# A modulation product with stationary weights, its pieces placed ahead of layer 0 and between the steps of a recurrence

## The chip, the cores and the metric

The kernel runs on one core of a Trainium2 chip. The metric is the device time of one execution, in microseconds (us). TensorE is called PE here, with its weight loads (PEld) shown beside its matmuls; VectorE is DVE, ScalarE is ACT, GpSimd is POOL, and SyncE (SP) issues most of the DMAs. SBUF is the working memory, PSUM the memory that PE writes its results to, in 8 banks.

## What is computed

One step of a two-layer trunk over 128 context tokens and 512 latent tokens, of width 1024. The change concerns the modulation vectors, of which every layer has six for each of two token groups. They depend on the conditioning vector alone, not on the tokens:

```python
def modulation(cvec, w_mod_l, b_mod_l):          # w_mod_l is 1024 x 6144
    m = jax.nn.silu(cvec) @ w_mod_l + b_mod_l
    return [t[:, None, :] for t in jnp.split(m, 6, axis=-1)]

for l in range(DEPTH):                           # DEPTH = 2
    sh1, sc1, g1, sh2, sc2, g2 = modulation(cvec, P['w_mod'][l], P['b_mod'][l])
    x, ctx_l = mixing_sublayer(x, l, sh1, sc1, g1, P, cache)
    x = channel_sublayer(x, l, sh2, sc2, g2, P)
```

`mixing_sublayer` is a normalisation that uses `sh1` and `sc1`, one input projection, three head groups one after the other (HGRN, latent attention, RWKV) and an output projection that ends with `g1`. HGRN and RWKV are recurrences, which the kernel computes in chunks. `channel_sublayer` uses the other three vectors; it is a dense SwiGLU in layer 0 and eight experts in layer 1.

## The kernel before

**Weights.** All large weights lie in one stream in HBM, cut in pairs of tiles of 1 MB (128 partitions x 2048 f32). SP loads them in the order of use into a ring of `RING` = 4 pairs: pair n is loaded when pair n - 4 has been used (`pair_used`). Each layer has 24 modulation pairs (`MOD_PAIRS`) and 12 pairs of the input projection. In the order before, the 24 of layer 0 come first, then the 12, then the 24 of layer 1.

**Modulation of layer 0** is a loop ahead of everything (`modulation` on PE, line 462 and after, with `mod_products` at 471). For each pair, PE makes 8 f32 matmuls: stationary is one piece of the conditioning vector (128x2), moving are 256 columns of weights. The result is a row of 2x256. ACT copies it to SBUF (`mod_rows`), PE turns it (`mod_turn`, line 479) and releases the pair by a small dummy matmul (`pair_is_used`, line 434), and ACT copies the turned 4 columns to `mod_raw`. When all 24 are there, DVE adds the bias and folds in the norm weights (`modulation` on DVE, L1480 and L1485). PE then makes the sums of the first norm (`norm_sums`, L508), which waits for ACT's squares (L1104), and ACT takes those up only after the loop.

**Modulation of layer 1** is done within RWKV of layer 0. RWKV doubles its chunks in 5 levels for each set of chunks (`RW_SETS`) and each of two directions; in each of the first 24 levels there is one modulation pair (`mod_group`): half of its matmuls stand between the level's products P (L815) and N (L827, L828), the other half after N, then `mod_finish` follows after the next level's P. Layer 1's RWKV has the same levels with no modulation among them.

**HGRN** has 8 steps with 5 groups each (`hgrn` on PE, L596 for step 0, L600 for the other 7). A group is 4 or 8 f32 matmuls over 64 partitions, with 128 stationary columns. DVE merges each group's result into `att` (L1614, L1616) and prepares the next steps (L1600 to L1605). After the steps PE turns the keys (L563), ACT copies them, PE makes the state updates (L619) and DVE chains them (L1626, L1631).

In the trace every f32 matmul of the code is two weight loads and two matmuls, so a count of x16 stands for 8 calls.

Of the kernel before, what the change touches and what calls it, by code (L numbers as in the profile page):

```python
# [28 lines left out]
ALU = mybir.AluOpType  # L29
# [3 lines left out]
P = 128  # L33
D = 1024
KD = D // P
# [20 lines left out]
RING = 4  # L56
# [29 lines left out]
FIRST = {(s, l): sum(n for _, _, n in STAGES[:i]) for i, (s, l, _) in enumerate(STAGES)}  # L86
PAIRS = sum(n for _, _, n in STAGES) - FFN_PAIRS[1]
# [69 lines left out]
for _d in range(2):  # L157
# [7 lines left out]
    **{n: 16 for n in ("sw_in", "hg_out", "ckv_out", "kpe_out", "rw_out")},  # L165
# [35 lines left out]
def build(nc, stream, const_d, vec_d, sw_d, x_d, c_d, y_d, ckv_d, kpe_d, hg_d, rw_d):  # L201
    with ExitStack() as ctx:
# [13 lines left out]
        modv = sb("modv", 96)  # L216
# [5 lines left out]
        fin = sb("fin", 256)  # L222
# [32 lines left out]

        mod_row = W[0:2, 48 * T:48 * T + 256]
        mod_raw = W[:, 48 * T + 512:48 * T + 608]

        def mod_group(l, d, pair, lev):

            g = (3 * d + RW_SETS.index(pair)) * 5 + lev
            return g if l == 0 and g < MOD_PAIRS else -1
# [55 lines left out]

        def halves(ap):
            return ap.rearrange("p (a b) -> p a b", a=2)  # L320
# [26 lines left out]
        def _(sp):  # L347
# [3 lines left out]
            for n in range(RING):  # L351
                load(n, n)
            groups = (PAIRS - RING) // RING
            with sp.Fori(0, groups) as i:
                for j in range(RING):

                    sp.wait_ge(pair_used, i * RING + (j + 1))
                    load(j, i * RING + (RING + j))
            for n in range(RING + groups * RING, PAIRS):
                sp.wait_ge(pair_used, n - RING + 1)  # L360
                load(n % RING, n)
            sp.wait_ge(pair_used, PAIRS)
            sp.wait_ge(S("rt_owner"), at("rt_owner", 0, 1))
            first = FIRST["ffn", 1]
# [20 lines left out]
            for l in range(DEPTH):  # L385
                for name in ("hg_out", "ckv_out", "kpe_out", "rw_out"):
                    sp.wait_ge(S(name), at(name, l, 16))
# [3 lines left out]
        def _(pool):  # L391
            for l in range(DEPTH):

                pool.wait_ge(S("ml_kp"), at("ml_kp", l, 1))
                kp = W[64:96, 50 * T:50 * T + KEYS]
                nc.gpsimd.tensor_copy(ml_k[64:96], kp[:, None, :].to_broadcast([32, MH, KEYS])
                                      ).then_inc(S("ml_kpe"), 1)
                if l == 0:
                    zero = W[:, 50 * T:50 * T + D]
                    pool.wait_ge(S("n_x"), at("n_x", 0, KD))  # L400
                    nc.gpsimd.memset(zero, 0.0).then_inc(S("zero"), 1)
                    pool.wait_ge(S("zero"), 1)
                    for b in range(BLOCKS):
                        nc.gpsimd.dma_start(xs_d[b * P:(b + 1) * P, :], zero).then_inc(S("xs_zero"), 16)
# [20 lines left out]
        def _(pe):  # L425
# [39 lines left out]
            def mod_products(n, bank, ks, groups=0):  # L465

                for k in ks:
                    if k == 0:
                        take(n, groups)
                    base = (n % RING) * PAIR + k * 256  # L470
                    last = mm(ps[0:2, bank, 0:256], cs[:, 2 * k:2 * k + 2], ring[:, base:base + 256],  # L471
                              start=(k == 0), stop=(k == KD - 1))
                if KD - 1 in ks:
                    last.then_inc(S("mod_row"), 1)

            def mod_turn(bank, row):

                for j in range(2):
                    last = pe.transpose(ps[:, bank, 256 + 2 * j:258 + 2 * j], row[:, j * P:(j + 1) * P], ident[0:2, 0:2])
                last.then_inc(S("mod_col"), 1)  # L480

            def modulation():

                pe.wait_ge(S("cs_ok"), 1)
                pe.wait_ge(S("const_in"), 16)

                def turn(i, j):
                    pe.wait_ge(S("mod_cp"), i * RING + (j + 1))
                    pair_is_used(4 + j)
                    mod_turn(4 + j, mod_row)  # L490

                with pe.Fori(0, MOD_PAIRS // RING) as i:
                    for j in range(RING):

                        pe.wait_ge(S("mod_out"), i * RING + (j - 1)) if j > 1 else None
                        mod_products(j, 4 + j, range(KD // 2), groups=i)
                        if j:
                            turn(i, j - 1)
                        mod_products(j, 4 + j, range(KD // 2, KD), groups=i)
                    turn(i, RING - 1)  # L500
# [74 lines left out]
            def hgrn(l):  # L575
# [3 lines left out]
                for step in range(8):  # L579
                    m = 1 << (step - 1) if step else 0  # L580
                    for c in range(NT):
# [20 lines left out]
                        last.then_inc(S("hg_s"), 1)  # L602
                pe.wait_ge(S("hg_qk"), at("hg_qk", l, 16))
# [4 lines left out]
                def update(d, c):  # L608
                    i = NT * d + c
                    return (6, 7, 0)[i // 4], i % 4 * P  # L610
# [127 lines left out]
            def rwkv(l):  # L738
# [9 lines left out]
                def mod_finish(g):  # L748
                    pe.wait_ge(S("mod_cp"), MOD_PAIRS + g + 1)
                    pair_is_used()  # L750
                    mod_turn(7, mod_row)
                    pe.wait_ge(S("mod_out"), MOD_PAIRS + g + 1)

# [16 lines left out]
                for d in range(2):  # L770
# [13 lines left out]
                    for pair in RW_SETS:  # L784
# [23 lines left out]
                        for lev in range(5):  # L808
                            g = mod_group(l, d, pair, lev)
# [7 lines left out]
                            if lev and mod_group(l, d, pair, lev - 1) >= 0:  # L817
                                mod_finish(mod_group(l, d, pair, lev - 1))
                            if g >= 0:
                                mod_products(FIRST["mod", 1] + g, 7, range(KD // 2))  # L820
# [9 lines left out]
                            if g >= 0:  # L830
                                mod_products(FIRST["mod", 1] + g, 7, range(KD // 2, KD))
                        if g >= 0:
                            mod_finish(g)
# [262 lines left out]
        def _(sc):  # L1096
# [33 lines left out]
            def norm(l, w):  # L1130
# [19 lines left out]
                if pre:  # L1150
                    if w == 0:
                        sc.wait_ge(S("mod_ok"), at("mod_ok", l, 1))
                    for k in range(KD):
                        sc.wait_ge(S("n_h"), at("n_h", l, w // 2 * KD + k + 1))
                        for g, (a, b) in enumerate(GROUPS):
# [3 lines left out]
                                       bias=modv[:, cb:cb + 1], scale=modv[:, ca:ca + 1])  # L1159
# [35 lines left out]
            def mla(l):  # L1195
                if l == 0:
                    for r in (0, 32, 96):
# [7 lines left out]
                for h in range(MH):  # L1205
# [3 lines left out]
                    copy(ml_q[0:QK, h, 0:SEQ], ps[0:QK, 2 * u + 1, 0:SEQ]).then_inc(S("ml_qa"), 1)  # L1209
                    if h % 2:  # L1210
# [36 lines left out]

            def rwkv(l):
# [18 lines left out]
                for d in range(2):  # L1267
                    if d:
                        sc.wait_ge(S("rw_yf"), at("rw_yf", l, NT))
# [16 lines left out]
                    for pair in RW_SETS:  # L1286
# [5 lines left out]
                        for lev in range(5):  # L1292
                            g = mod_group(l, d, pair, lev)
                            if g >= 0:
                                mod_rows(7, MOD_PAIRS + g)
                                sc.wait_ge(S("mod_col"), MOD_PAIRS + g + 1)
                                copy(mod_raw[:, 4 * g:4 * g + 4], ps[:, 7, 256:260]).then_inc(S("mod_out"), 1)
# [72 lines left out]
            def mod_rows(bank, g, more=0):  # L1370
                sc.wait_ge(S("mod_row"), more + (g + 1))
                copy(mod_row, ps[0:2, bank, 0:256]).then_inc(S("mod_cp"), 1)

            for l in range(DEPTH):
                if l == 0:
                    sc.dma_start(cs[:], c_d).then_inc(S("c_in"), 16)
                    sc.dma_start(vec[:], vec_d).then_inc(S("vec_in"), 16)
                    sc.dma_start(const[:], const_d).then_inc(S("const_in"), 16)
                    sc.dma_start(x[:], x_d).then_inc(S("x_in"), 16)
                    sc.dma_start(sw[:], sw_d[0]).then_inc(S("sw_in"), 16)  # L1380
# [5 lines left out]
                    with sc.Fori(0, MOD_PAIRS // RING) as i:  # L1386
                        for j in range(RING):
                            mod_rows(4 + j, j, i * RING)
                            sc.wait_ge(S("mod_col"), i * RING + (j + 1))
                            copy(W[:, bass.ds(i * (4 * RING) + (48 * T + 512 + 4 * j), 4)], ps[:, 4 + j, 256:260]  # L1390
                                 ).then_inc(S("mod_out"), 1)
# [4 lines left out]
                sc.dma_start(hg_d[l], fin[:]).then_inc(S("hg_out"), 16)  # L1396
                mla(l)
                rwkv(l)
                sc.wait_ge(S("rw_fin"), at("rw_fin", l, 2))
                sc.dma_start(rw_d[l], fin[:]).then_inc(S("rw_out"), 16)  # L1400
# [16 lines left out]
                n0, s0 = FIRST["ffn", l], split0[l] + IN_PAIRS + OUT_PAIRS  # L1417
# [26 lines left out]
        def _(ve):  # L1444
# [8 lines left out]
            def setup():  # L1453
# [16 lines left out]
                ve.wait_ge(S("const_in"), 16)  # L1470
# [4 lines left out]
            def modulation(l):  # L1475

                ve.wait_ge(S("mod_out"), (l + 1) * MOD_PAIRS)
                ve.drain()
                bc = lambda ap: ap[:, :, None].to_broadcast([P, ap.shape[1], 2])
                tt(modv[:].rearrange("p (a b) -> p a b", b=2), mod_raw.rearrange("p (a b) -> p a b", b=2),  # L1480
                   bc(V(l, V_BMOD, 48)), ALU.add)
                ve.drain()
                for chunk, nw, one in ((1, 0, 1.0), (2, 1, 0.0), (4, 2, 1.0), (5, 3, 0.0)):
# [764 lines left out]
```

## Time and profile before

| | |
|---|---|
| three runs | 3764.18, 3765.82, 3779.22 us (median 3765.82) |
| the profiled execution | 3764.5 us, span of its instructions 3762.9 us |
| PE / PEld busy | 3156.9 / 2642.5 us (84% / 70%) |
| DVE / ACT / POOL busy | 1665.8 / 1006.4 / 40.5 us |
| chain that ended last, by engine | PE 81%, DVE 10%, ACT 4%, DMA 1% |
| mean granted PE clock | 0.853 of 2.4 GHz |

The profile is of one execution. PE is the engine that the chain follows nearly all the way, so the question at each place is how long PE's own work is there and at which of its two clocks (1.2 or 2.4 GHz, shown as 0.50 and 1.00) it runs. A matmul's end is modelled, so durations of a run of matmuls are best taken from start to start.

### The profile page before, as it was taken

What the parts mean: (1) busy time and instruction counts of PE and PEld (TensorE: products, weight loads), DVE (VectorE), ACT (ScalarE), POOL (GpSimd) and SP (SyncE); (2) the same over time, 40 slices, a digit from 0 to 9 for tenths busy, and PEclk for the clock granted to TensorE, in tenths of its full rate; (3) what the DMA queues carried; (4) which work ended last, traced back from release to release, by engine and by line L of the source; (5) the groups of instructions that cost most, each with busy time, mean ns of one, the idle gap of its engine ahead of it and who ended that gap; (6) DMA issues with size and microseconds to landing.
All of it is one profiled execution on the core that took longest, in us unless ns stands there. A gap on an engine that the chain in (4) does not pass through costs nothing.

```text
span 3762.9 us, 45313 instructions
## 1 busy us (share of the span) xinstructions
PE 3156.9 (84%) x19387; PEld 2642.5 (70%) x19387; DVE 1665.8 (44%) x2334; ACT 1006.4 (27%) x1294; POOL 40.5 (1%) x44
## 2 busy tenths in 40 slices
PE   8798897688688869999969889667687838999995
PEld 3598766466566869997669866556576826888884
DVE  0225445423433252210051635553443347888886
ACT  1311143100100231110031104310100226777773
POOL 0000000000000010000000000000000010000001
PEclk9897588887887889999989659877686968999997
DMA  7311000121010131211101000000000019999995
GB/s 301 109 68 45 2 2 1 38 75 57 34 68 1 72 129 67 78 67 63 61 34 68 34 3 1 1 1 1 1 1 1 2 58 365 400 395 398 393 391 209
DMA packets 63076, 385.02 MB, mean 102 GB/s; under 512 B 6640, under 2 KB 12720, under 8 KB 21808
## 3 DMA queue, kind: packets, MB, share of 16 engines
q1 hardware_dynamic: 53296, 343.95, 23.9%
q0 software_dynamic: 5328, 19.40, 1.3%
q10 hardware_dynamic: 4272, 19.06, 1.2%
q8 instruction: 138, 2.26, 0.2%
q14 instruction: 42, 0.34, 0.0%
HBM read 356.01 MB, written 26.38 MB: 102 GB/s over the span
## 4 chain that ended last, share of the span: by engine, by line
PE 81%; DVE 10%; ACT 4%; DVEq 2%; issue 1%; DMA 1%; POOL 0%; ACTq 0%; SPq 0%; POOLq 0%
PE ps L448 13%; PE ps L1032 10%; PE ps L452 6%; PE ps L958 5%; PE ps L1036 5%; PE ps L471 5%; PE ps L600 3%; PE ps L815 3%; PE ps L828 3%; PE ps L827 2%; PE ps L696 2%; PE ps L707 2%; PE ps L518 1%; PE ps L508 1%; PE ps L862 1%
## 5 line engine op out<-in xcount | busy, mean ns | idle before, releaser
L1100 ACT ACTIVATE work<-ps 128x512 f32<-128x512 f32 (+9 forms) x499 | 204.1, 442 | 1511.5 <-PE ps L845 325.2
L448 PE MATMUL ps<-work_r,work_r 128*128 128x320 f32 x3328 | 519.5, 314 | 84.7 <-DVE work_r L1501 84.7
L448 PEld LDWEIGHTS ps<-work_r,work_r 128*128 128x128 f32 x3328 | 500.9, 192 | 86.6 <-ACT work_r L1100 44.3
L1032 PE MATMUL ps<-hi_r,sw_r 128*128 128x512 f32 x1632 | 396.0, 395 | 17.2 <-ACT hi_r L1100 10.4
L1032 PEld LDWEIGHTS ps<-hi_r,sw_r 128*128 128x128 f32 x1632 | 308.2, 191 | 81.6 <-issue 18.2
L452 PE MATMUL ps<-work_r,work_r 128*128 128x320 f32 x1664 | 260.9, 309 | 0.0
L2000 DVE TENSOR_TENSOR raw_r<-ring,hi_r 128x2048 fp32r<-128x2048 f32 x104 | 233.6, 2289 | 39.2 <-ACT hi_r L1100 39.2
L452 PEld LDWEIGHTS ps<-work_r,work_r 128*128 128x128 f32 x1664 | 248.3, 188 | 0.0
L2000 DVE TENSOR_TENSOR raw_r<-work,hi_r 128x2048 fp32r<-128x2048 f32 x100 | 224.7, 2289 | 33.3 <-ACT hi_r L1100 33.2
L1100 ACT ACTIVATE hi_r<-ring 128x2048 fp32r<-128x2048 f32 x104 | 193.4, 1909 | 69.3 <-PE ps L1036 54.0
L1100 ACT ACTIVATE hi_r<-work 128x2048 fp32r<-128x2048 f32 x100 | 186.2, 1910 | 66.1 <-PE ps L1036 63.5
L1036 PE MATMUL ps<-raw_r,sw_r 128*128 128x512 f32 x816 | 201.8, 389 | 0.0
L471 PE MATMUL ps<-ring,cs 128*2 128x256 f32 x768 | 182.9, 387 | 21.1 <-DMA const<-const_d 16.1
L1100 ACT ACTIVATE work_r<-ring 128x1024 fp32r<-128x1024 f32 x108 | 113.5, 1055 | 297.2 <-PE ps L452 272.6
L958 PE MATMUL ps<-work,ring 128*128 128x320 f32 x704 | 192.0, 434 | 0.8 <-DVEq L1450 0.8
L815 PE MATMUL ps<-work 128*128 128x128 f32 x800 | 124.5, 311 | 79.3 <-DVE work L1822 54.2
L815 PEld LDWEIGHTS ps<-work 128*128 128x128 f32 x800 | 111.0, 218 | 96.5 <-DVE work L1822 56.9
L1036 PEld LDWEIGHTS ps<-raw_r,sw_r 128*128 128x128 f32 x816 | 153.2, 188 | 31.8
L958 PEld LDWEIGHTS ps<-work,ring 128*128 128x128 f32 x704 | 132.9, 190 | 54.9 <-DVEq L1450 0.9
L828 PE MATMUL ps<-work 128*128 128x128 f32 x800 | 156.6, 294 | 2.6 <-DVE work L1827 2.4
L827 PE MATMUL ps<-work 128*128 128x128 f32 x640 | 138.2, 301 | 9.4 <-DVE work L1827 9.4
L1496 DVE TENSOR_TENSOR work_r<-ring,work_r 128x1024 fp32r<-128x1024 f32 x108 | 127.6, 1220 | 28.2 <-ACT work_r L1100 24.9
(319 smaller groups left out, 4278.7 us busy)
## 6 DMA issues: line engine op xcount, KB each, us to landing
ring<-stream_d SPq DMA_DIRECT2D x217, 1024.0 KB, 6.0
work<-stream_d SPq DMA_DIRECT2D x100, 1024.0 KB, 8.4
moe_x<-work POOLq DMA_DIRECT2D x17, 512.0 KB, 4.8
work<-moe_x SPq DMA_DIRECT2D x17, 512.0 KB, 10.1
moe_y<-work ACTq DMA_DIRECT2D x17, 512.0 KB, 8.1
sw<-sw_d ACTq DMA_DIRECT2D x2, 2336.0 KB, 18.4
x<-x_in ACTq DMA_DIRECT2D x1, 2560.0 KB, 22.1
y<-x SPq DMA_DIRECT2D x5, 512.0 KB, 3.5
```

Of the source, the lines that this page charges most:

```text
L448: mm(out, stat(hi, k), mov(x_, k, i), start=(k == 0 and x_ == 0), stop=False)
L452: last = mm(out, stat(lo, k), mov(0, k, i), start=False, stop=(k == KD - 1))
L471: last = mm(ps[0:2, bank, 0:256], cs[:, 2 * k:2 * k + 2], ring[:, base:base + 256], start=(k == 0), stop=(k == KD - 1))
L815: last = mm(ps[:, RW_BANK[c % 2], i * P:(i + 1) * P], lt[:, i], tt[:, i], start=True, stop=True)
L827: mm(ps[:, b + 1, i * P:(i + 1) * P], uu[:, c, i], pp[:, i], start=True, stop=True)
L828: last = mm(ps[:, b + 2, i * P:(i + 1) * P], pp[:, i], uu[:, c, i], start=True, stop=True)
L958: last = mm(ps[:, 2 * u + hf, 0:HALF], ring[:, base:base + P], slot(16 + k)[:, hf * HALF:(hf + 1) * HALF], start=(k == 0), stop=(k == KF - 1))
L1032: mm(ps[:, bank, :], a[:, k * P:(k + 1) * P], moving(w_, k), start=(k == 0 and a is hi), stop=False)
L1036: last = mm(ps[:, bank, :], hi[:, k * P:(k + 1) * P], moving(w_, k), start=False, stop=(k == KD - 1))
L1100: return act(dst, src, ACT.Copy)
L1496: tt(part(u, 1), ring[:, base:base + KD * P], part(u, 0).bitcast(F32), ALU.subtract).then_inc(w_lo[u], 1)
L2000: tt(raw_lo(n), raw(n), w_high(n).bitcast(F32), ALU.subtract).then_inc(S("e_lo"), 1)
```

## The change

The product is turned round: a 128x128 tile of modulation weights is stationary, and the conditioning vector (2 columns) is moving. The result then comes out by feature, 2 columns for each of 96 tiles, all of them in PSUM bank 7, so that the row, its copies and its turning go away. A pair (`mod_piece`) is now 16 f32 matmuls of 128x128 by 2 columns, and the last of them releases the pair. The first 8 pairs of layer 0 (`MOD_HEAD`), which hold the first norm's shift and scale, stay ahead of layer 0. The other 16 and the 24 of layer 1 follow one by one after each of the 40 groups of layer 0's HGRN. DVE makes `modv` in two portions. The levels of RWKV lose their modulation work.

With it go: loads of the stream in a list instead of a loop; `const` loaded in two parts and `sw` after the first norm; the HGRN final state kept in a work slot (`hg_final`) instead of `fin`, HGRN's updates in banks 6, 0, 1, and the two halves of RWKV's final state written one after the other from ACT, with waits of POOL, ACT and DVE that guard the reuse.

```diff
+LOADS = [("mod", 0, 0, MOD_HEAD), ("in", 0, 0, IN_PAIRS), ("mod", 0, MOD_HEAD, MOD_PAIRS), ("mod", 1, 0, MOD_PAIRS),
+         ("out", 0, 0, OUT_PAIRS), ("ffn", 0, 0, FFN_PAIRS[0]), ("in", 1, 0, IN_PAIRS), ("out", 1, 0, OUT_PAIRS)]
+ORDER = [AT[s, l] + i for s, l, a, b in LOADS for i in range(a, b)]
+MOD_REST = [(0, i) for i in range(MOD_HEAD, MOD_PAIRS)] + [(1, i) for i in range(MOD_PAIRS)]
...
@@ SP
-            for n in range(RING):
-                load(n, n)
-            groups = (PAIRS - RING) // RING
-            with sp.Fori(0, groups) as i:
...
+            for n in range(PAIRS):
+                if n >= RING:
+                    sp.wait_ge(pair_used, n - RING + 1)
+                load(n % RING, ORDER[n])
@@ POOL
+                pool.wait_ge(S("hg_out"), at("hg_out", l, 16))
@@ PE
-            def mod_products(n, bank, ks, groups=0):
...
-                    last = mm(ps[0:2, bank, 0:256], cs[:, 2 * k:2 * k + 2], ring[:, base:base + 256],
-                              start=(k == 0), stop=(k == KD - 1))
...
+            def mod_piece(n, l, i, last_one=False):
+
+                take(n)
+                for u in range(2):
+                    for k in range(KD):
+                        base, col = (n % RING) * PAIR + k * 256 + u * P, 96 * l + 4 * i + 2 * u
+                        last = mm(ps[:, 7, col:col + 2], ring[:, base:base + P], cs[:, 2 * k:2 * k + 2],
+                                  start=(k == 0), stop=(k == KD - 1))
...
+                last.then_inc(pair_used, 1)
...
                 pe.wait_ge(S("cs_ok"), 1)
+                for i in range(MOD_HEAD):
+                    mod_piece(FIRST["mod", 0] + i, 0, i, i == MOD_HEAD - 1)
                 pe.wait_ge(S("const_in"), 16)
...
                         last.then_inc(S("hg_s"), 1)
+                        if l == 0:
+                            mod_piece(FIRST["in", 0] + IN_PAIRS + n, *MOD_REST[n], last_one=(n == len(MOD_REST) - 1))
...
-                            if g >= 0:
-                                mod_products(FIRST["mod", 1] + g, 7, range(KD // 2))
...
@@ ACT
                     sc.dma_start(cs[:], c_d).then_inc(S("c_in"), 16)
+                    sc.dma_start(const[:, 0:C_LEV], const_d[:, 0:C_LEV]).then_inc(S("const_in"), 16)
+                    sc.dma_start(x[:], x_d).then_inc(S("x_in"), 16)
                     sc.dma_start(vec[:], vec_d).then_inc(S("vec_in"), 16)
-                    sc.dma_start(const[:], const_d).then_inc(S("const_in"), 16)
-                    sc.dma_start(x[:], x_d).then_inc(S("x_in"), 16)
-                    sc.dma_start(sw[:], sw_d[0]).then_inc(S("sw_in"), 16)
+                    sc.dma_start(const[:, C_LEV:], const_d[:, C_LEV:]).then_inc(S("level_in"), 16)
...
-                    with sc.Fori(0, MOD_PAIRS // RING) as i:
-                        for j in range(RING):
-                            mod_rows(4 + j, j, i * RING)
...
                 norm(l, 0)
+                if l == 0:
+                    sc.dma_start(sw[:], sw_d[0]).then_inc(S("sw_in"), 16)
...
+            def final_state(l, d):
+                sc.wait_ge(S("rw_fin"), at("rw_fin", l, d + 1))
+                sc.dma_start(rw_d[l][:, d * P:(d + 1) * P], fin[:]).then_inc(S("rw_out"), 16)
@@ DVE
+            def modulation(first, count):
...
+                for i in range(first, first + count):
+                    l, chunk = divmod(i, 6)
+                    m = modv[:, i * 16:i * 16 + 16].rearrange("p (a b) -> p a b", b=2)
+                    tt(m, ps[:, 7, i * 16:i * 16 + 16].rearrange("p (a b) -> p a b", b=2), bc(V(l, V_BMOD + chunk * KD, KD)), ALU.add)
...
+                if l == 0:
+                    ve.wait_ge(S("mod_mm"), 2)
+                    modulation(2, 10)
                 for d in range(2):
                     ve.wait_ge(S("hg_u"), at("hg_u", l, d + 1))
```

## Rows read from the trace of the kernel before

**Rows 1.** The profile page: the span, and the ring's loads: KB each, median us to landing.
```profile
span 3762.9 us, 45313 instructions
...
ring<-stream_d SPq DMA_DIRECT2D x217, 1024.0 KB, 6.0
```

**Rows 2.** Stretches: PE, PEld, DVE, ACT, POOL busy; clock; DMA share; GB/s.
```profile
0.01:16.00 15.99, 0.00 (x0) 0.00 (x0) 1.33 (x11) 2.99 (x4) 0.20 (x4) 1.00 0.89 359
16.00:119.50 103.50, 100.67 (x480) 42.86 (x480) 0.07 (x1) 12.92 (x47) 0.00 (x0) 1.00 0.76 280
335.10:405.10 70.00, 64.81 (x600) 64.33 (x600) 60.78 (x128) 0.00 (x0) 0.00 (x0) 0.50 0.00 1
343.00:403.00 60.00, 59.83 (x562) 59.64 (x559) 51.19 (x113) 0.00 (x0) 0.00 (x0) 0.50 0.01 2
```

**Rows 3.** In order of time, the start to layer 0's projection: start, duration, what.
```profile
5.96 0.22 ACT L1382 ACTIVATE cs<-cs 128x16 f32<-128x16 f32 x1 [1.15 <-DMA cs<-c_in]
...
120.78 8.88 PE L508 MATMUL ps<-work,const 128*128 128x320 f32 x32 [1.08 <-ACT work L1104]
...
151.31 6.48 PE L448 MATMUL ps<-work_r,work_r 128*128 128x320 f32 x32 [21.65 <-DVE work_r L1501]
```

**Rows 4.** The ring tile up to 130 us: landing of its 28 loads.
```profile
DMA to landing us min/median/max: 4.7/4.8/22.0
```

**Rows 5.** Groups by line, 300 to 460 us: HGRN's step groups on PE.
```profile
L600 PE MATMUL ps<-work 64*128 64x64 f32 x560 | 60.0, 416 | 0.0
L596 PE MATMUL ps<-work 64*128 64x128 f32 x40 | 5.0, 433 | 10.6 <-DVE work L1579 7.7 <-DVE work L1614 2.9
```

**Rows 6.** In order of time: matmuls of 128x128 by 2 columns.
```profile
465.74 0.56 PE L644 MATMUL ps<-const,work 128*128 128x2 f32 x2 [5.79 <-DVE work L1655]
...
471.71 0.57 PE L646 MATMUL ps<-const,work 128*128 128x2 f32 x2
...
2927.53 2.45 PE L527 MATMUL ps<-const,work 128*128 128x2 f32 x20 [3.22 <-DVE work L1903]
```

**Rows 7.** Stretches around these matmuls, columns as in rows 2.
```profile
463.00:464.50 1.50, 0.00 (x0) 0.00 (x0) 1.43 (x2) 0.00 (x0) 0.00 (x0) 1.00 0.00 0
...
466.00:467.50 1.50, 1.50 (x9) 1.50 (x8) 1.18 (x2) 0.00 (x0) 0.00 (x0) 0.50 0.00 0
...
2927.50:2929.00 1.50, 1.48 (x14) 1.48 (x14) 0.00 (x0) 0.00 (x0) 0.00 (x0) 1.00 0.06 11
```

**Rows 8.** Stretches of RWKV, layer 0 then layer 1, and the sums of five each.
```profile
706.24:893.05 186.81, 167.82 (x1019) 116.60 (x1019) 58.50 (x93) 12.62 (x43) 0.00 (x0) 0.87 0.24 85
893.05:989.87 96.82, 63.95 (x649) 51.69 (x649) 45.90 (x95) 12.47 (x15) 0.00 (x0) 0.71 0.00 1
989.87:1163.66 173.79, 146.50 (x898) 109.91 (x898) 58.40 (x93) 9.38 (x32) 0.00 (x0) 0.84 0.15 55
sum 566.34, PE 449.36 PEld 334.75 DVE 213.37 ACT 49.50 POOL 0.00; mean PE 89.87 PEld 66.95 DVE 42.67 ACT 9.90 POOL 0.00
...
2481.17:2621.34 140.17, 111.77 (x718) 98.75 (x718) 57.78 (x93) 4.44 (x13) 0.00 (x0) 0.77 0.00 1
2621.34:2725.16 103.82, 72.22 (x649) 57.37 (x649) 45.99 (x95) 12.58 (x15) 0.00 (x0) 0.62 0.00 1
2725.16:2863.79 138.63, 110.58 (x719) 98.13 (x719) 57.77 (x93) 4.47 (x14) 0.00 (x0) 0.80 0.00 1
sum 491.44, PE 365.58 PEld 310.75 DVE 212.11 ACT 36.52 POOL 0.00; mean PE 73.12 PEld 62.15 DVE 42.42 ACT 7.30 POOL 0.00
```

**Rows 9.** The chain that ended last: L448 of layer 0's output projection.
```profile
1248.19 7.45 PE ps L448 x32
1257.99 4.69 PE ps L448 x32
```

**Rows 10.** In order of time: what follows HGRN's steps.
```profile
405.14 4.53 PE L563 MATMUL ps<-const,work 128*128 128x128 f32 x20 [2.31 <-DVE work L1601]
...
411.51 0.29 DVE L1626 COPY fin<-ps 128x128 f32<-128x128 f32 x1 [6.10 <-PE ps L619]
```

More of the change, by code:

```diff
@@ L254, in build @@
         w_lo = [S("w_lo", u) for u in range(2)]
[L256 to L262, printed above, removed]
         def slot(i, n=1):
@@ L349, in load @@
                 sp.dma_start(ring[:, j * PAIR:(j + 1) * PAIR], stream[n]).then_inc(pair_in[j], 16)
-            for n in range(RING):
-                load(n, n)
-            groups = (PAIRS - RING) // RING
-            with sp.Fori(0, groups) as i:
-                for j in range(RING):
[L357 to L361, printed above, removed]
+            for n in range(PAIRS):
+                if n >= RING:
+                    sp.wait_ge(pair_used, n - RING + 1)
+                load(n % RING, ORDER[n])
             sp.wait_ge(pair_used, PAIRS)
             sp.wait_ge(S("rt_owner"), at("rt_owner", 0, 1))
-            first = FIRST["ffn", 1]
+            first = AT["ffn", 1]
             owner = [sp.value_load(owner_i[:, b:b + 1], min_val=0, max_val=(NE - 1) * EXP_PAIRS) for b in range(BLOCKS)]
@@ L463, in gemm_pair @@
                 pair_is_used()
-            def mod_products(n, bank, ks, groups=0):
[L467 to L470, printed above, removed]
-                    last = mm(ps[0:2, bank, 0:256], cs[:, 2 * k:2 * k + 2], ring[:, base:base + 256],
-                              start=(k == 0), stop=(k == KD - 1))
[L473 to L480, printed above, removed]
+            def mod_piece(n, l, i, last_one=False):
[5 more added lines that the diff above has]
+                                  start=(k == 0), stop=(k == KD - 1))
+                if last_one:
+                    last.then_inc(S("mod_mm"), 1)
+                    last = mm(ps[:, 6, 508:510], ring[:, base:base + P], cs[:, 0:2], start=True, stop=True)
+                last.then_inc(pair_used, 1)
             def modulation():
                 pe.wait_ge(S("cs_ok"), 1)
+                for i in range(MOD_HEAD):
+                    mod_piece(FIRST["mod", 0] + i, 0, i, i == MOD_HEAD - 1)
                 pe.wait_ge(S("const_in"), 16)
[L487 to L500, printed above, removed]
             def norm_sums(l, w):
@@ L1473, in setup @@
                 ve.drain()
-            def modulation(l):
-                ve.wait_ge(S("mod_out"), (l + 1) * MOD_PAIRS)
-                ve.drain()
[L1479 to L1483, printed above, removed]
-                    m = modv[:, chunk * 16:chunk * 16 + 16].rearrange("p (a b) -> p a b", b=2)
-                    stt(m, m, one, bc(V(l, V_NW + nw * KD, KD)), ALU.add, ALU.mult)
-                done("mod_ok", l)
+            def modulation(first, count):
+                bc = lambda ap: ap[:, :, None].to_broadcast([P, ap.shape[1], 2])
+                for i in range(first, first + count):
+                    l, chunk = divmod(i, 6)
+                    m = modv[:, i * 16:i * 16 + 16].rearrange("p (a b) -> p a b", b=2)
+                    tt(m, ps[:, 7, i * 16:i * 16 + 16].rearrange("p (a b) -> p a b", b=2), bc(V(l, V_BMOD + chunk * KD, KD)), ALU.add)
+                ve.drain()
+                for i in range(first, first + count):
+                    l, chunk = divmod(i, 6)
+                    m = modv[:, i * 16:i * 16 + 16].rearrange("p (a b) -> p a b", b=2)
+                    if chunk % 3:
+                        nw = {1: 0, 2: 1, 4: 2, 5: 3}[chunk]
+                        stt(m, m, 1.0 if chunk % 3 == 1 else 0.0, bc(V(l, V_NW + nw * KD, KD)), ALU.add, ALU.mult)
+                done("mod_ok")
             def split_pair(n, s, more=0):
@@ L1525, in norm @@
                         xs = x[:, k * T + a:k * T + b]
-                        last = stt(xs, slot(F0 + k)[:, a:b], modv[:, col:col + 1], xs, ALU.mult, ALU.add)
+                        last = stt(xs, slot(F0 + k)[:, a:b], modv[:, 96 * l + col:96 * l + col + 1], xs, ALU.mult, ALU.add)
                     last.then_inc(S("n_x"), 1)
@@ L2070, in _ @@
             for l in range(DEPTH):
-                modulation(l)
+                if l == 0:
+                    ve.wait_ge(S("mod_mm"), 1)
+                    modulation(0, 2)
                 norm(l, 0)
+                if l == 0:
+                    level_setup()
                 projection(l)
```

74 lines of the change are left out of this document (29 added, 45 removed).

## The prediction

> **What bounds the kernel now.** The profiled execution took 3764.5 us, its span is 3762.9 us [rows 1], and the median of the three runs, 3765.82 us, is 1.3 us above it. I make the sum against the profiled execution and add that 1.3 at the end. I read the shares of the chain first: 81% of it is PE, so time comes or goes where PE's own queue gets shorter or longer. Then I read three stretches that the change touches.
>
> At the start PE waits for 16 us and then works 103.5 us through the 24 pairs of layer 0, 4.3 us a pair, at the full clock [rows 2]. The first norm's sums start at 120.78 us and the projection at 151.31 us [rows 3]: nothing of layer 0 overlaps the loop.
>
> HGRN's steps take 70.0 us, with PE busy for 64.8 of them and DVE for 60.8; from 343 to 403 us PE is busy for 59.8 of 60 us, all of it at a granted clock of 0.50 [rows 2]. So PE has about 5 us of idle time there in which to hide anything.
>
> In RWKV of layer 0, two stretches hold the levels with modulation pairs; the same stretches of layer 1 have none. They are 186.81 and 173.79 us against 140.17 and 138.63 us [rows 8]. This is the change's own experiment on that part, already in the trace.
>
> **Price of one new piece.** A piece is 16 calls of 128x128 by 2 columns, and this very form is in the trace: at L644 to L646 fifteen calls run back to back, and from the first to the last start are 471.71 - 465.74 = 5.97 us for 14 of them, 426 ns a call [rows 6]. The clock there fell from 1.00 to 0.50 as they began and stayed at 0.50 [rows 7]. So a piece is 16 x 426 ns = 6.82 us at that clock. At the full clock ten calls of L527 took 2.45 us [rows 6, 7], 245 ns each with the last one's end in it, so a piece is 3.92 us at most; half of 6.82, 3.41 us, is the other end. The old pair was 4.3 us, so turning the product round is a gain only at the full clock.
>
> Which clock will the pieces have? Between the steps of HGRN they stand among L600's matmuls, which kept PE busy for 60 us on end and had 0.50 throughout [rows 2]; the two-column matmuls by themselves also had 0.50, after an idle stretch that had shown 1.00 [rows 7]. I see no row where either kind brought the clock up, and take 0.50.
>
> The Trainium skill ("TensorE: Matmul & The Clock Gate", section on LDWEIGHTS) gives a weight load as its columns divided by 1.2, in ns, whatever the clock, which is 107 ns for 128 columns. By that a piece of 32 loads would be an estimated 3.4 us at either clock, and the sum below would come out 24 us under the time before. The 426 ns for a call of two loads at 0.50 speak against it here.
>
> **Front, removed and moved.** The conditioning vector is ready at 6.2 us [rows 3]. Each load of the ring's first 28 landed between 4.7 and 22.0 us after its issue [rows 4], so the first pair can be there then. Eight pieces at 6.82 us end at 60.8 us. At the full clock the loads would set the end instead: 8.4 MB of weights and 4.6 MB of x, const and vec at the 359 GB/s of the first 16 us [rows 2] take 36 us, and with a last piece the end is 39.7 us. The clock stood at 1.00 through the idle 16 us [rows 2], so I give the first piece 3.4 us and the other seven 6.82 us, which ends at 57.3, and say 58 because an early load may come late by a fraction. ACT's squares are long done by then, since ACT no longer sits in the loop. Norm sums take 8.9 us at the full clock [rows 3]; starting at 0.50 I add 2.8 us, which is what 32 calls' records lost at the output projection's start, 7.45 against 4.69 us [rows 9]. Then the 21.65 us to the projection as before [rows 3]. It starts at 58 + 8.9 + 2.8 + 21.65 = 91.3 instead of 151.3 us: **-60 us** (bounds -57 with all pieces at half clock, -81 with all at full).
>
> **HGRN, added.** 40 pieces x 6.82 = 273 us, and the groups' own 60.0 + 5.0 us [rows 5], which PE now does one after the other: 338 us instead of 70.0. **+268 us.** DVE needs at most 61 us for its part and falls off the path; between two of its deadlines now lie whole pieces. Loads: each pair is asked for when a slot is free, four ahead, and needed 8.4 us after the one before; a load takes 6.0 us in the median [rows 1], so I cost them at nothing. If that cover failed, a piece would wait a part of 6 us. The wait for the ring ahead of each piece has no row of its own: between nothing, as at L600 whose waits leave no gaps in 60 us [rows 5], and 0.4 us. I take nothing; 40 x 0.4 = 16 us goes to the upper end. DVE's 18 small instructions of the second `modulation` come when the last piece ends, while DVE would wait 411.51 - 405.14 = 6.4 us for the turned keys and updates [rows 10]; at some 0.3 us each they fit, and they would cost at most 5 us uncovered.
>
> **RWKV, removed.** Layer 0 gets layer 1's instruction stream. The whole stage was 566.34 us (661.17 to 1227.51) against 491.44 us (2436.09 to 2927.53): **-74.9 us** [rows 8]. The level stretches alone would give 46.6 + 35.2 = 81.8; the other 7 are the stretch between the two directions, 96.82 against 103.82 us, where the clock was 0.71 against 0.62 [rows 8]. I take the whole stage, since levels without modulation lead into that stretch in both cases, and keep 81.8 as a bound.
>
> **The rest at nothing.** SP's list of loads waits for the same counts as its loop. `sw` is issued from ACT's queue at about 90 us and needed only after the projection. POOL's and ACT's waits for the HGRN state's store, and DVE's for RWKV's first half, stand tens of us behind the stores; on ACT the wait for RWKV's state stands ahead of a wait that ends later. DVE's level masks and a second `modulation` in layer 1's start are under 1 us either way.
>
> **Sum.** -60 + 268 - 75 = +133 us; 3764.5 + 133 + 1.3 = **3899 us**. The saving of 135 us would just pay for 40 pieces of 3.5 us; above that price the kernel is slower.
>
> **Rivals.** *The pieces raise the clock* (faster). PE would then be busy at 1.00 through HGRN: pieces of 3.41 to 3.92 us, groups at 32.5 instead of 65 us, so 169 to 189 us for the steps, +99 to +119; the front -81; RWKV -75. That is 3709 to 3729 us. For it: the clock was 1.00 during the old loop [rows 2]. Against it: that loop had 256 moving columns, and both kinds that will alternate here ran at 0.50. It decides against my sign where a piece is below 3.5 us, so nearly all pieces would need the full clock. Chance 0.06.
>
> *A weight load costs the same at both clocks* (faster, a little). Pieces of 3.41 us between groups at 0.50: 136 + 65 - 70 = +131; front -81; RWKV -75: 3741 us. The fifteen calls at 426 ns are against it [rows 6]. Chance 0.03.
>
> *The front keeps the full clock, HGRN doesn't.* 3764.5 - 81 + 268 - 75 + 1.3 = 3878 us: still slower, inside my range. Chance 0.15, counted within the forecast.
>
> *The pieces wait for the ring or for each other* by 0.4 us each: 3915 us, also inside. *Half of the pieces at each clock*: some 3830 us or less, slower or about the same: 0.03.
>
> **How the numbers follow.** Forecast with its two variants 0.88, the full clock 0.06, the constant load price 0.03, mixed clocks 0.03. Low end: front -81, RWKV -82, and one or two pieces at the full clock after the projection, 3764.5 + 1.3 + 268 - 163 - 5 = 3866. High end: front -57, RWKV -75, gaps of 16, 3764.5 + 1.3 + 268 + 16 - 132 = 3918. The range 3866 to 3918 leaves out the two faster rivals and the mixed one, 0.12, and a little beyond its ends. A measurement of this kernel can tell about 0.5% (19 us) from no change: slower by more 0.89, within 0.02, faster by more 0.09.
>
> **What would show it.** In the profile after: a granted clock of 0.50 through layer 0's HGRN and a run of two-column matmuls of 6.8 us between groups; steps of 338 us; DVE waiting for PE there; layer 0's RWKV within a few us of layer 1's; the projection starting near 91 us. It is wrong if the clock there is 1.00, or if a call takes much less than 426 ns at 0.50, as it might where accumulating calls in a row overlap in a way that L644's don't.

## The result, and the profile after

The changed kernel takes 3910.26 us in the median of four runs (3907.13 to 3919.66), the kernel before 3766.39 us in the same comparison: a ratio of 1.038, with a 95% interval of 1.035 to 1.041. The prediction was 3899 us in 3866 to 3918. The profiled execution after has a span of 3911.0 us, 148.1 us more than the span of before [rows 1].

First the stretches of the changed kernel, with the columns of [rows 2]: the eight pieces at the front, the projection, HGRN's steps, the middle of these steps, and then from the steps' end to RWKV, layer 0's RWKV, and all that follows it.

```profile
6.64:61.42 54.78, 54.78 (x257) 54.78 (x258) 1.09 (x8) 7.74 (x11) 0.00 (x0) 1.00 0.67 267
95.02:278.67 183.65, 173.59 (x1200) 173.45 (x1201) 42.96 (x56) 38.16 (x41) 0.00 (x0) 0.98 0.22 81
278.67:630.17 351.50, 351.50 (x1883) 345.64 (x1884) 63.04 (x135) 0.00 (x0) 0.00 (x0) 0.50 0.34 117
340.00:600.00 260.00, 260.00 (x1406) 256.12 (x1406) 45.85 (x101) 0.00 (x0) 0.00 (x0) 0.50 0.34 119
...
630.17:887.81 257.64, 211.38 (x1194) 163.16 (x1194) 116.11 (x267) 83.83 (x178) 5.30 (x1) 0.77 0.02 6
887.81:1375.91 488.10, 362.68 (x2758) 308.31 (x2759) 211.97 (x381) 36.52 (x59) 0.00 (x0) 0.74 0.00 1
1375.91:3910.90 2534.99, 2147.71 (x12643) 1855.31 (x12643) 1213.40 (x1479) 796.73 (x881) 36.57 (x39) 0.87 0.32 122
```

Set against the same landmarks of before [rows 2, 3, 8, 10], this says where the 148.1 us came from:

| stretch | before, us | after, us | difference | predicted |
|---|---|---|---|---|
| start to the projection's first matmul | 151.31 | 95.02 | -56.3 | -60 |
| projection to HGRN's steps | 183.8 | 183.65 | -0.1 | 0 |
| HGRN's steps | 70.0 | 351.5 | +281.5 | +268 |
| steps' end to RWKV | 256.1 | 257.6 | +1.6 | 0 |
| RWKV, layer 0 | 566.3 | 488.1 | -78.2 | -75 |
| the rest | 2535.4 | 2535.0 | -0.4 | 0 |

In HGRN's steps PE is busy for 351.50 of 351.50 us at a granted clock of 0.50. DVE's 63.04 us are about what they were (60.78 in [rows 2]); it now waits for PE. No load is late: in the trace's list of waits PE waits for no pair of the ring between 278.67 and 630.17 us. The same stretch by groups (line, engine, operation, shapes, count, busy time, mean ns, idle before it) and, below it, in order of time (start, duration, what):

```profile
L467 PE MATMUL ps<-cs,ring 128*128 128x2 f32 x1280 | 279.4, 353 | 0.0
L579 PE MATMUL ps<-work 64*128 64x64 f32 x560 | 71.1, 426 | 0.0
L575 PE MATMUL ps<-work 64*128 64x128 f32 x40 | 6.1, 458 | 7.7 <-DVE work L1542 7.7
...
329.88 6.99 PE L467 MATMUL ps<-cs,ring 128*128 128x2 f32 x32
336.80 2.04 PE L579 MATMUL ps<-work 64*128 64x64 f32 x16
338.76 6.99 PE L467 MATMUL ps<-cs,ring 128*128 128x2 f32 x32
345.68 2.04 PE L579 MATMUL ps<-work 64*128 64x64 f32 x16
```

L467 is the piece (32 records are its 16 calls), L579 and L575 the groups that were L600 and L596 [rows 5]. Whole pieces and groups take turns. From a piece's start to the group's it is 336.80 - 329.88 = 6.92 us, and on to the next piece 1.96 us, 8.88 together.

The end of the steps, in order of time, with idle time before and its releaser in brackets:

```profile
622.75 6.99 PE L467 MATMUL ps<-cs,ring 128*128 128x2 f32 x32
...
629.78 0.91 DVE L1443 TENSOR_TENSOR modv<-ps,vec 128x16 f32<-128x16 f32 x10 [4.55 <-PE ps L467]
...
630.03 4.31 PE L542 MATMUL ps<-const,work 128*128 128x128 f32 x20
...
630.76 0.69 DVE L1450 SCALAR_TENSOR_TENSOR modv<-modv,vec 128x16 f32<-128x16 f32 x7
...
635.70 0.29 DVE L1592 COPY work<-ps 128x128 f32<-128x128 f32 x1 [4.26 <-PE ps L600]
```

DVE's second modulation is over by 631.5 us, under the turning of the keys (L542), and DVE is idle another 4.26 us until PE's updates are there. It costs nothing, as said.

### The profile page after: what moved, and what is told of

Its sections match the earlier page's. It is cut to its first block, busy times and chain, and to the rows that moved or that the text cites. A ratio compares the mean times of both kernels' runs of the same rounds, so it can differ in the third digit from the quotient of the medians.

```text
span 3911.0 us, 45901 instructions
## 1 busy us (share of the span) xinstructions
PE 3313.6 (85%) x19967; PEld 2908.5 (74%) x19967; DVE 1666.2 (43%) x2344; ACT 980.1 (25%) x1198; POOL 42.1 (1%) x44
## 4 chain that ended last, share of the span: by engine, by line
PE 82%; DVE 10%; ACT 3%; DVEq 2%; issue 1%; DMA 1%; POOL 0%; ACTq 0%; SPq 0%; POOLq 0%
PE ps L444 13%; PE ps L998 10%; PE ps L467 8%; PE ps L448 6%; PE ps L924 5%; PE ps L1002 5%; PE ps L579 3%; PE ps L798 3%; PE ps L789 2%; PE ps L797 2%; PE ps L677 2%; PE ps L688 2%; PE ps L487 1%; PE ps L497 1%; PE ps L828 1%
## 5 line engine op out<-in xcount | busy, mean ns | idle before, releaser
L1066 ACT ACTIVATE work<-ps 128x512 f32<-128x512 f32 (+7 forms) x403 | 177.9, 482 | 1625.3 <-PE ps L811 494.7
L467 PE MATMUL ps<-cs,ring 128*128 128x2 f32 x1536 | 334.2, 353 | 6.6 <-ACT cs L1346 6.6
L467 PEld LDWEIGHTS ps<-cs,ring 128*128 128x128 f32 x1536 | 330.6, 332 | 11.9 <-ACT cs L1346 6.6
L448 PE MATMUL ps<-work_r,work_r 128*128 128x320 f32 x1664 | 260.9, 309 | 0.0
L448 PEld LDWEIGHTS ps<-work_r,work_r 128*128 128x128 f32 x1664 | 248.3, 188 | 0.0
L789 PE MATMUL ps<-work 128*128 128x128 f32 x800 | 126.7, 311 | 92.4 <-DVE work L1788 53.9
L798 PE MATMUL ps<-work 128*128 128x128 f32 x800 | 163.3, 304 | 3.1 <-DVE work L1793 3.1
L1579 DVE COPY_PREDICATED work<-work,ps 128x512 f32<-128x512 uint32 x70 | 49.4, 724 | 263.9 <-PE ps L579 263.0
```

The costliest lines, as they stand in the source:

```text
L448: last = mm(out, stat(lo, k), mov(0, k, i), start=False, stop=(k == KD - 1))
L467: last = mm(ps[:, 7, col:col + 2], ring[:, base:base + P], cs[:, 2 * k:2 * k + 2], start=(k == 0), stop=(k == KD - 1))
L789: last = mm(ps[:, RW_BANK[c % 2], i * P:(i + 1) * P], lt[:, i], tt[:, i], start=True, stop=True)
L798: last = mm(ps[:, b + 2, i * P:(i + 1) * P], pp[:, i], uu[:, c, i], start=True, stop=True)
L1066: return act(dst, src, ACT.Copy)
```

## Experiments

The theory to be tested is that of the prediction: PE works through 16 calls a piece one after the other, each with two weight loads of 128 columns, and at the clock of 0.50 that the stretch has, a call takes 426 ns, whoever stands beside it. Rivals: the pieces wait for the ring or for each other; the place between 64-row groups is what holds the clock down; RWKV, where the 24 pieces of layer 1 were, would hide them. The kernel before stood at 3773.31 us in the comparison of the first four runs and at 3775.85 us in that of the last three.

**Wider calls.** Each call writes 128 columns, the same two 64 times, with the weight loads, the place and the result unchanged.

```diff
-  last = mm(ps[:, 7, col:col + 2], ring[:, base:base + P], cs[:, 2 * k:2 * k + 2],
+  last = mm(ps[:, 7, col:col + 128].rearrange("p (a b) -> p a b", b=2), ring[:, base:base + P],
+            cs[:, None, 2 * k:2 * k + 2].to_broadcast([P, 64, 2]),
```

> The change with one edit: each of the 16 calls of a piece has 128 moving columns instead of 2, the two of the conditioning vector 64 times over; the surplus columns fall on places of the bank that later pieces overwrite or nobody reads. Theory A (the piece is 32 weight loads, and costs 6.9 us because runs of two-column matmuls leave the clock at half): calls with 128 columns ran at the full clock in RWKV's levels, so the clock goes to 1.00 in HGRN and at the front, a piece falls from 6.9 to 3.4 to 3.9 us, a group with its hand-over from 1.96 to about 1.1, the steps from 351 to 180 to 205 us, and the time from 3910 to 3725 to 3765 us, although PE does 64 times the columns. Theory B (a piece is slow for another reason: its weights come fresh from the ring, or sixteen calls accumulate one after the other in one place of one bank): more columns can't help; pieces stay at 6.9 us or grow, and the time is 3910 us or more.

Measured: 3743.36 us, a ratio of 0.991 to before (0.989 to 0.994): 0.9% faster than the kernel before, which is clear of the noise but small, and 4% faster than the changed kernel. The front's pieces, the steps and the middle of them as stretches, and two pieces and groups in order of time:

```profile
6.20:44.06 37.86, 33.32 (x256) 32.94 (x257) 1.08 (x8) 7.77 (x11) 0.00 (x0) 0.95 0.95 380
260.69:454.41 193.72, 193.72 (x1883) 185.92 (x1884) 62.94 (x131) 0.00 (x0) 0.00 (x0) 0.99 0.61 212
300.00:450.00 150.00, 150.00 (x1484) 144.22 (x1484) 47.12 (x103) 0.00 (x0) 0.00 (x0) 1.00 0.63 218
...
333.96 3.84 PE L467 MATMUL ps<-cs,ring 128*128 128x128 f32 x32
337.72 1.16 PE L580 MATMUL ps<-work 64*128 64x64 f32 x16
338.81 3.84 PE L467 MATMUL ps<-cs,ring 128*128 128x128 f32 x32
```

With 64 times the columns a piece takes 3.76 us in place of 6.92 and a group 1.09 in place of 1.96. The clock reads 1.00 in place of 0.50. The same loads of the same ring and the same accumulation run in little more than half the time, so neither the ring nor a wait of fixed length sets the price; it goes with the clock. The sum of this run goes the same way as the prediction's: the projection starts at 74.71 us (-76.6), the steps cost +123.7, RWKV -65.5, the other stretches -2.1 together, which makes -20.5 us, its span of 3742.4 against 3762.9.

**Wider, but not as wide.** The same with 64 columns, 32 copies of the two.

```diff
+  last = mm(ps[:, 7, col:col + 64].rearrange("p (a b) -> p a b", b=2), ring[:, base:base + P],
+            cs[:, None, 2 * k:2 * k + 2].to_broadcast([P, 32, 2]),
```

> As the kernel with 128 moving columns, with 64 of them. Theory A: the nearest rows with 64 columns, HGRN's groups and RWKV's chain, ran at half clock, so I expect the clock to stay at 0.50 in HGRN, pieces at 6.8 to 6.9 us and a time of 3905 to 3915 us; if it goes to 1.00 all the same, pieces of 3.4 us and about 3720 us. Theory B: 3910 us or more with any number of columns.

Measured: 3914.33 us, of one execution.

```profile
300.00:600.00 300.00, 300.00 (x1597) 291.90 (x1597) 49.11 (x105) 0.00 (x0) 0.00 (x0) 0.50 0.35 117
...
332.11 7.09 PE L467 MATMUL ps<-cs,ring 128*128 128x64 f32 x32
339.13 2.03 PE L580 MATMUL ps<-work 64*128 64x64 f32 x16
```

The clock is 0.50, and a piece takes 7.02 us, as with two columns within 0.1. The 62 further columns add 0.1 us to a piece, and PEld is busy for 291.90 of 300 us: at both widths the weight loads set the pace, and the columns are all but hidden behind them.

**The old form at the new place.** The 40 pieces between the groups, but with the vector's two columns stationary and 256 weight columns moving. The eight pieces of the front keep the new form.

```diff
...
-  base, col = (n % RING) * PAIR + k * 256 + u * P, 96 * l + 4 * i + 2 * u
-  last = mm(ps[:, 7, col:col + 2], ring[:, base:base + P], cs[:, 2 * k:2 * k + 2],
+  last = mm(ps[0:2, 6, 0:256], cs[:, 2 * k:2 * k + 2], ring[:, base + k * 256:base + k * 256 + 256],
```

> Place and form taken apart: the 40 pieces stand between HGRN's step groups as in the changed kernel, but in the form of the kernel before (the conditioning vector's two columns stationary, 256 weight columns moving, 8 calls a pair). Their sums are not turned or used, so the layers' later modulation is left out of the result; one matmul fills bank 7 in their place. Theory A (the two-column form holds the clock at half; neither the place nor the groups do): granted clock 1.00 in the steps, a pair at 3.4 to 3.7 us, groups at about 33 us, steps 170 to 195 us against 351.5, the whole 3725 to 3765 us. Rival (the place does it: 64-row groups in between hold the clock at 0.50 whatever stands among them): clock 0.50, a pair of 8 calls at some 7.2 us, steps about 350 us, the whole 3900 to 3915 us.

Measured: 3737.74 us, of one execution. (It leaves out the turning of the rows, so it is no finished rival of the wide form.)

```profile
278.03:463.51 185.48, 185.48 (x1244) 90.68 (x1245) 62.86 (x132) 0.00 (x0) 0.00 (x0) 0.99 0.62 221
...
334.67 3.62 PE L476 MATMUL ps<-ring,cs 128*2 128x256 f32 x16
338.22 1.16 PE L588 MATMUL ps<-work 64*128 64x64 f32 x16
```

Steps of 185.5 us with the clock at 0.99: the place among the 64-row groups does not hold the clock down. In the form of the kernel before, 40 pieces in HGRN cost 185.5 - 70.0 = 115.5 us without their turning, not 281.5. The difference is the form's.

**The move taken back.** Layer 1's 24 pieces, in the two-column form, in the levels of layer 0's RWKV where they were, now each whole behind the level's products P; 16 pieces stay in HGRN. One more matmul fills layer 1's place in bank 7 ahead of them.

```diff
-  if l == 0:
+  if l == 0 and n < 16:
       mod_piece(FIRST["in", 0] + IN_PAIRS + n, ...)
...
+  g = (3 * d + RW_SETS.index(pair)) * 5 + lev
+  if l == 0 and g < MOD_PAIRS:
+      mod_piece(FIRST["mod", 1] + g, 1, g)
```

> The move taken apart from the form: 24 of the 40 two-column pieces (layer 1's) stand where the kernel before had them, in the levels of layer 0's RWKV; 16 stay between HGRN's groups. Layer 1's sums are made but not used. HGRN's steps should be 40 groups and 16 pieces, 60 + 5 + 16 x 7.16 = 180 us at a clock of 0.50, 172 us less than in the changed kernel. Theory A (each two-column piece costs 16 x 426 ns wherever the clock is half, 3.4 us where it is full, and nothing hides it in RWKV): the levels grow by 24 x 3.4 = 82 us if the clock in them stays where it is and by up to 24 x 6.8 = 164 us where it falls, so the whole is 3819 to 3902 us. Rival (RWKV's levels have idle PE time that takes the pieces in): RWKV about 490 us, the whole 3740 us.

Measured: 3891.08 us, of one execution. HGRN's steps, then RWKV, as stretches:

```profile
280.35:462.98 182.63, 180.33 (x1117) 177.32 (x1117) 61.57 (x128) 0.00 (x0) 0.00 (x0) 0.50 0.27 93
718.93:1357.09 638.16, 515.18 (x3526) 463.03 (x3526) 211.90 (x381) 36.54 (x59) 0.00 (x0) 0.69 0.12 40
```

The steps lose 351.5 - 182.6 = 168.9 us, 7.0 a piece, and RWKV gains 638.2 - 488.1 = 150.1 us, 6.3 a piece. That is near the upper end of what was expected. PE's idle time in the stage is 123.0 us against 125.4 in the changed kernel, so RWKV hides next to nothing of them; its clock falls from 0.74 to 0.69. The old form's pairs had cost 78.2 / 24 = 3.3 us each there. Taking the move of 24 pieces back is worth 19 us of the 144; the form in which they are computed costs about as much at either place.

The same trace has the piece at both clocks. Two of the 24 pieces and then all of them within the stage (PE and PEld busy with the pieces alone; clock; DMA share; GB/s):

```profile
795.66:799.15 3.49, 3.49 (x32) 3.49 (x32) 1.00 0.00 0
927.90:934.59 6.69, 6.69 (x32) 6.69 (x32) 0.50 0.00 0
718.93:1357.09 638.16, 119.25 (x768) 120.66 (x768) 0.69 0.12 40
```

Between RWKV's calls of 128 columns, five pieces ran at 1.00 throughout and took 3.49 us, eight at 0.50 took 6.69, and the others lie between. So the same two-column piece takes little more than half as long where the clock is full. The pieces themselves are 119 of the 150 us; the other 31 us are PE's other matmuls, which keep it busy for some 33 us longer while the mean clock is lower.

**Half of each piece.** 8 of the 16 calls in the 40 pieces of HGRN; the other half of those products is left out.

```diff
-  for k in range(KD):
+  for k in range(KD if i < MOD_HEAD and l == 0 else KD // 2):
...
```

> The change with each of the 40 pieces in HGRN cut to 8 of its 16 calls; the other half of those products is left out. The loads of the ring stay as they are. Theory A: 320 calls of 427 ns fewer, 137 us less: the steps take about 215 us instead of 351 and the time is about 3774 us, with the clock still at 0.50. Theory B, if the ring or a wait set the pace of a piece: less than 100 us is gained.

Measured: 3785.29 us, of one execution, with steps of 214.9 us at a clock of 0.50, and in order of time:

```profile
332.97 3.57 PE L467 MATMUL ps<-cs,ring 128*128 128x2 f32 x16
336.47 2.04 PE L579 MATMUL ps<-work 64*128 64x64 f32 x16
338.44 3.57 PE L467 MATMUL ps<-cs,ring 128*128 128x2 f32 x16
```

Half a piece takes 3.50 us, a whole one 6.92: 8 calls are 3.42 us, 427 ns a call, and some 0.1 us stays whatever the piece's length. The group takes 1.97 us in both. So a call has a price, and the change between group and piece has one of its own. The whole came out 11 us above what was expected for it. 7 us of that lie behind RWKV (2542.4 us in place of 2535.0), where nothing was changed.

**In one block.** The 40 two-column pieces after the last group, not between groups.

```diff
-                        if l == 0:
-                            mod_piece(FIRST["in", 0] + IN_PAIRS + n, *MOD_REST[n], ...)
+                for n in range(len(MOD_REST) if l == 0 else 0):
+                    mod_piece(FIRST["in", 0] + IN_PAIRS + n, *MOD_REST[n], ...)
```

> The change with the 40 pieces moved from between the groups of HGRN to one block behind the last group. Theory A with the 0.34 us of each period put down to the hand-over between a 64-partition group and a 128-partition piece: one hand-over is left of 40, so 350 - 13 = about 338 us for groups and pieces together (65 to 70 and 273), and 3895 to 3900 us. If the 0.34 us is instead the price of each piece's wait for the ring, nothing changes: 3910 us. If interleaving hides something that I don't see (DVE's merges behind the pieces), it is slower: up to 3915 to 3920 us.

Measured: 3904.91 us, 1.036 of before (1.033 to 1.040), a little above the 3895 to 3900 us expected. The profile is of the fastest of the four executions, 3883.1 us; RWKV, where nothing differs, took 17 us less in it than in the changed kernel's profile, so the steps are compared and not the whole. Groups and pieces in turn, as stretches, and the ends of the block in order of time:

```profile
279.80:347.00 67.20, 64.25 (x601) 63.64 (x601) 58.34 (x123) 0.00 (x0) 0.00 (x0) 0.53 0.00 1
347.00:620.58 273.58, 273.58 (x1283) 273.58 (x1284) 2.87 (x13) 0.00 (x0) 0.00 (x0) 0.50 0.43 150
...
346.93 13.38 PE L467 MATMUL ps<-cs,ring 128*128 128x2 f32 x62
...
620.01 0.57 PE L471 MATMUL ps<-cs,ring 128*128 128x2 f32 x2
```

40 pieces take 620.01 - 346.93 = 273.1 us, 6.83 each; the prediction had 273. The steps are 340.8 us, 10.7 less than with the pieces between the groups. Most of what the prediction lacked in HGRN is thus the turn from one kind of tile to the other. For the whole kernel that gain is not told from none: the two intervals overlap.

**Wide and in one block.** The first edit and this one together.

```diff
-  if l == 0:
-      mod_piece(...)
+  for n in range(len(MOD_REST) if l == 0 else 0):
+      mod_piece(...)
...
+  last = mm(ps[:, 7, col:col + 128].rearrange("p (a b) -> p a b", b=2), ring[:, base:base + P],
+            cs[:, None, 2 * k:2 * k + 2].to_broadcast([P, 64, 2]),
```

> The wide form (each call writes 128 columns, the same two 64 times) with the 40 pieces in one block after HGRN's last group, for the full result. Beside the run with 128 columns between the groups (steps 193.7 us, clock 1.00 in both kinds) it tells whether the wide pieces lend their clock to the groups. If they do, the groups by themselves fall back to 0.50: 67 us for the groups as in the block of two-column pieces, then 40 x 3.45 = 138 us, 205 us and a few more until the clock rises, so 10 to 15 us slower than the run with the pieces between, about 3755 us. If the groups' clock has nothing to do with the pieces, or the change between 64-row and 128-row tiles costs most: 33 + 138 = 171 us, about 3720 us.

Measured: 3758.29 us, 0.995 of before (0.993 to 0.997). The profile is of the slowest of the six executions, 3769.9 us. The groups, then the pieces' first 15 us and the rest, as stretches:

```profile
268.14:330.02 61.88, 61.88 (x577) 61.76 (x577) 52.84 (x116) 0.00 (x0) 0.00 (x0) 0.50 0.01 1
330.02:345.00 14.98, 14.98 (x115) 14.98 (x116) 2.49 (x8) 0.00 (x0) 0.00 (x0) 0.85 0.50 150
345.00:470.00 125.00, 125.00 (x1122) 125.00 (x1121) 0.00 (x0) 0.00 (x0) 0.00 (x0) 1.00 0.87 295
```

By themselves the groups are back at 0.50 and 61.9 us; the clock rises only when the wide pieces begin. The steps take 212.9 us, 19.2 more than with the wide pieces between the groups, which halve the groups' time as well as their own. In the whole that difference is not settled: 3758 against 3743 us come from different comparisons, and the intervals of their ratios to before, 0.993 to 0.997 and 0.989 to 0.994, overlap a little.

## Why the prediction was right, and where it was off

**The price of a piece** was right: 426 ns a call from a row of another line [rows 6], and 427 ns measured in the half pieces and 6.83 us a piece in the block. So was **the clock**: 0.50 through the steps. Both rows it rested on, step groups alone at 0.50 [rows 2] and two-column calls alone at 0.50 [rows 7], hold for the two mixed.

The Trainium skill ("TensorE: Matmul & The Clock Gate", section on LDWEIGHTS) gives a load as its columns divided by 1.2, in ns, with no clock in the formula: 107 ns for 128 columns. A call has two loads, and from one load to the next the runs show 213 ns at 0.50 (427 / 2), and at 1.00 109 ns with two columns (3.49 us for 32 in RWKV) and 111 ns with 128 (125.00 us for 1122 records in the wide block). The second and third are near the page's figure and the first is twice it, so the measurement decides: here a load with its matmul slows with the clock. The rival of a constant price would have given 3741 us (25 us under the time before; the prediction says 24). The prediction's price at the full clock, 3.41 to 3.92 us a piece, holds too, with 3.49.

**HGRN's steps** were +281.5, not +268. The step that failed is "I take nothing" for what stands between a group and a piece. I looked for it in waits for the ring. PE never waited for the ring; it loses 0.25 us on a group (1.96 against 60.0 / 35 = 1.71 [rows 5]) and 0.10 on a piece (6.92 against 6.82), 40 x 0.35 = 14 us. The bound of 0.4 us a piece held the size, for a reason that I had not named. The block shows that it goes with the alternation. Waits for semaphores alone are not it: in the block each piece still waits for its pair of the ring and takes 6.83 us, 32 loads of 213 ns, and the groups by themselves still wait for DVE's merges and take 1.71 us. What in the turn between 64-row and 128-row tiles makes the 0.35 us isn't shown.

**The front** was -56.3, not -60. The norm sums (11.7 us as predicted) and the chain to the projection (21.65) are right; the pieces end at 61.4 and not at 58 us. The step that failed is "the clock stood at 1.00 through the idle 16 us, so I give the first piece 3.4 us". The row says 1.00 for the whole stretch of eight pieces, 6.64 to 61.42, but 128 calls in 54.78 us are 428 ns each: the half rate, from the first piece on. The 1.00 is no record there (see the last section). The bound of -57 for all pieces at half clock was the right value.

**RWKV** was -78.2, not -74.9. Layer 0's stage has the instructions of layer 1's, as said. The 3 us are within what this stage does by itself: with the same instructions it took 488.1 us here, 500.8 in the run with 128 columns and 471.0 in the block run, at mean clocks of 0.74, 0.71 and 0.78. That it came out so near to one row of layer 1 is in part luck, and a price a piece in this stage is uncertain by 15 us over 24 pieces, 0.6 us each.

**The rest at nothing** held, to 1.6 and 0.4 us.

**The faster rival**, pieces that raise the clock, priced at 3709 to 3729 us, did not come about with two columns. With 128 columns it did, at 3743 us: its front (-76.6, not -81: PE was idle for 4.5 us among the pieces while the loads landed) and its RWKV (-65.5, not -75) were less than the rival had, and its steps with 193.7 us a little longer than the 169 to 189. The price at which the sign changes, 3.5 us a piece by the prediction's sum, fits both kernels without being measured: 40 pieces that add (193.7 - 70.0) / 40 = 3.1 us each go with a kernel 0.9% faster, and 7.0 us with one 3.8% slower. The 3.1 us are less than a wide piece's own 3.76, because the groups beside it got shorter too; the prediction's 3.5 leaves the groups at 65 us.

## What to carry to other kernels

Turning a product with few columns round, so that the large operand becomes the stationary one, makes it a chain of weight loads; price it by a row of the same form, at the clock of the place where it will stand. Where PE is busy on end at 0.50 nothing is hidden in it, and work that is moved there is paid in full. A matmul that also writes useless columns was the cheaper one here, for its neighbours too; try such forms in place and read the neighbours' time as well.

## What the runs showed of the hardware

**The clock column at the start of a span.** It reads 1.00 wherever the trace has no entry for the clock yet. In the changed kernel the first entry stands at 67.4 us and is a rise to full, in the middle of the norm sums (61.70 to 73.37 us); in the kernel before it stands at 21.6 us, in the run with 128 columns at 11.4 us, and is a rise there too. So the column's first visible change is a later one. In the changed kernel it comes at about 78 us, after PE has gone idle at 73.4 us (0.82 in the first of these stretches, 0.50 in the second):

```profile
73.40:80.00 6.60, 0.00 (x0) 0.00 (x0) 5.71 (x3) 0.74 (x1) 0.00 (x0) 0.82 0.00 0
80.00:88.00 8.00, 0.00 (x0) 0.00 (x0) 7.44 (x11) 7.82 (x14) 0.00 (x0) 0.50 0.00 0
```

Up to the first entry PE's own pace contradicts the 1.00. In the run with 128 columns the column reads 1.00 in both of these stretches:

```profile
6.20:10.00 3.80, 3.78 (x17) 3.78 (x18) 0.00 (x0) 1.27 (x1) 0.00 (x0) 1.00 1.05 443
10.00:14.00 4.00, 4.00 (x32) 4.00 (x31) 0.00 (x0) 0.00 (x0) 0.00 (x0) 1.00 1.07 459
```

17 records in 3.78 us are 222 ns each, 32 in 4.00 us are 125 ns: the rate nearly doubles within this "1.00". The trace of before had it too, in its first 24 matmuls of the loop against 24 later ones (the chain of waits; start, duration, what):

```profile
16.06 8.05 PE ps L471 x24
...
35.64 5.27 PE ps L471 x24
```

I had read the column and not the durations.

**In HGRN's steps the form of the calls decided the clock.** PE was busy without a gap in HGRN's steps of five kernels (the changed one, 64 and 128 columns, half pieces, old form). With calls of 2 and of 64 columns the clock was 0.50; with calls of 128 columns, and with the old form's 256 moving columns, it was 1.00, and the step groups beside them went from 1.96 to 1.09 us. The form is not all of it elsewhere: between RWKV's calls of 128 columns the two-column piece ran at either clock. Why is not shown.

**Tiles of 64 rows went two at a time.** A step group also has 16 loads of 128 columns, but takes 1.71 us at 0.50 by itself, 107 ns a load [rows 5], half of a piece's 213. In the trace of before most loads of the groups start 46 to 167 ns after the one before and 213 ns after the last but one. That fits two 64-row halves, each at the 213 ns of a 128-row tile, side by side; the price of a piece carries over to calls over all 128 rows, not to these.
